# Four instead of five inner tiles on the unnormalized hidden state in five feed-forward layers, and the normalized input made in two lots of four

## What was changed

Three tables of constants change; no function is edited. `UNITS` goes from 5 to 4: tile 4 of the five FFNs is multiplied with u instead of v. `GAINED` makes the first four gained tiles in step 0 (before: two in step 0, two in step 1). `SPLIT_U` makes u in step 2 (d = 0 to 3) and step 3 (d = 4 to 7) instead of two, three and three in steps 2, 3 and 4. Since the ada counter runs from step `UNITS` on, each of these FFNs counts two grains more (0.72 of a piece).

```
 LINEAR = [("f2", 0), ("f1", 1), ("f2", 1), ("f3", 0), ("f3", 1)]
-UNITS = 5
+UNITS = 4
 TE = T + 2
 V_STEP = 320
 
-GAINED = {0: (0, 1), 1: (2, 3), 2: (4, 5, 6, 7)}
-SPLIT_U = {2: (0, 1), 3: (2, 3, 4), 4: (5, 6, 7)}
+GAINED = {0: (0, 1, 2, 3), 2: (4, 5, 6, 7)}
+SPLIT_U = {2: (0, 1, 2, 3), 3: (4, 5, 6, 7)}
```

## The computation

```
def rmsnorm(x, gain):
    y = x * rsqrt(mean(x * x, axis=-1) + NORM_EPS)
    return y * gain
def modulate(h, shift, scale):
    return h * (1.0 + scale) + shift
def swiglu(u, wg, wu, wd):
    return (silu(u @ wg) * (u @ wu)) @ wd
...
u = modulate(rmsnorm(h, norm_ffn1[l]), mod[:, :, 0], mod[:, :, 1])
h = h + 0.5 * (1.0 + mod[:, :, 2]) * swiglu(u, ffn1_wg[l], ffn1_wu[l], ffn1_wd[l])
```

## Baseline

| | |
|---|---|
| three runs | 2021.35, 2024.43, 2029.01 us (median 2024.43) |
| the profiled execution: its time, its span | 2034.13 us, 2032.1 us |
| TensorE (PE) busy | 96% of the span |
| VectorE (DVE) busy | 74% |
| ScalarE (ACT) busy | 53% |
| GpSimd (POOL) busy | 10% |
| mean granted TensorE clock | 0.992 |

### Profiler output for the unedited kernel

The page is one execution under the profiler, slowest core; times in us unless marked ns, Lnnn a source line. Parts: engine busy times, 40 slices in busy tenths (PEclk is TensorE's granted clock), DMA queues, the critical chain, the costliest instruction groups (busy, mean ns, idle before and its releaser), DMA issues.

```text
span 2032.1 us, 38097 instructions
## 1 busy us (share of the span) xinstructions
PE 1951.7 (96%) x15882; PEld 1906.7 (94%) x15882; DVE 1497.5 (74%) x2274; ACT 1068.5 (53%) x1708; POOL 199.8 (10%) x199
## 2 busy tenths in 40 slices
PE   6999999999999999999999989998999999999998
PEld 6999899899999999999899989998999899989998
DVE  6777877787777677878776767778767778777553
ACT  4554655474446444663654455454644455547453
POOL 3100012120001000022200010001200100012000
PEclk9999999999999999999999999999999999999999
DMA  9678655557785776755567856466577765455552
GB/s 369 235 283 322 241 214 190 206 190 268 275 295 203 254 287 243 252 182 210 218 235 254 306 188 213 169 231 232 185 260 272 272 206 194 179 184 184 187 191 104
DMA packets 83836, 466.38 MB, mean 230 GB/s; under 512 B 9425, under 2 KB 9553, under 8 KB 44497
## 3 DMA queue, kind: packets, MB, share of 16 engines
q1 hardware_dynamic: 48544, 334.98, 45.8%
q10 hardware_dynamic: 35120, 128.99, 17.8%
HBM read 462.88 MB, written 1.05 MB: 228 GB/s over the span
## 4 chain that ended last, share of the span: by engine, by line
PE 56%; DVE 8%; ACT 4%; issue 1%; POOL 0%; DVEq 0%; ACTq 0%
PE bank L729 55%; DVE low L1872 3%; ACT high L1313 1%; DVE ada_ring L1847 1%; DVE u_split L1923 1%; PE bank L1114 1%; DVE region L2355 0%; ACT full L1439 0%; DVE region L2406 0%; DVE rope_t L2037 0%; DVE sil L2042 0%; ACT L1447 0%; DVE tmp L1893 0%; ACT sil L1447 0%; DVE v L1916 0%
## 5 line engine op out<-in xcount | busy, mean ns | idle before, releaser
L1872 DVE TENSOR_TENSOR low<-ring,high 128x1024 fp32r<-128x1024 f32 x616 | 752.6, 1233 | 322.2 <-issue 201.3
L729 PE MATMUL bank<-u_split,high 128*128 128x256 f32 x5664 | 749.1, 282 | 17.9 <-DVE u_split L1923 16.4
L729 PEld LDWEIGHTS bank<-u_split,high 128*128 128x128 f32 x5664 | 699.0, 189 | 27.0 <-DVE u_split L1923 19.0
L1313 ACT ACTIVATE high<-ring 128x1024 fp32r<-128x1024 f32 x616 | 618.0, 1044 | 77.4 <-PE bank L729 60.8
L729 PE MATMUL bank<-u_split,low 128*128 128x256 f32 (+1 forms) x2832 | 414.5, 280 | 1.4 <-DVE low L1872 1.4
L729 PEld LDWEIGHTS bank<-u_split,low 128*128 128x128 f32 (+1 forms) x2832 | 366.3, 188 | 2.4 <-DVE low L1872 2.0
L1847 DVE SCALAR_TENSOR_TENSOR ada_ring<-ada_ring,cond 128x1024 f32<-128x1024 f32 x242 | 300.2, 1240 | 7.0 <-DMA ada_ring<-ada 7.0
L729 PE MATMUL bank<-hid,high 128*128 128x256 f32 x2112 | 273.4, 280 | 1.0 <-ACT high L1313 0.9
L729 PEld LDWEIGHTS bank<-hid,high 128*128 128x128 f32 x2112 | 257.5, 189 | 1.4 <-ACT high L1313 1.4
L1499 ACT ACTIVATE sil<-bank 128x256 f32<-128x256 f32 x107 | 41.0, 383 | 208.6 <-PE bank L729 207.7
L729 PE MATMUL bank<-hid,low 128*128 128x256 f32 x1056 | 150.0, 280 | 0.0
(11 more groups left out here) (234 smaller groups left out, 2109.8 us busy)
## 6 DMA issues: line engine op xcount, KB each, us to landing
ring<-stream SPq DMA_DIRECT2D x302, 1024.0 KB, 5.6
ada_ring<-ada ACTq DMA_DIRECT2D x240, 512.0 KB, 4.7
region<-ada SPq DMA_DIRECT2D x6, 1024.0 KB, 12.4
ring<-stream SPq DMA_DIRECT2D x4, 640.0 KB, 4.4
region<-na_bias ACTq DMA_DIRECT2D x2, 1024.0 KB, 5.7
ring<-stream SPq DMA_DIRECT2D x4, 512.0 KB, 4.4
cst<-const SPq DMA_DIRECT2D x1, 1600.0 KB, 9.8
region<-ada ACTq DMA_DIRECT2D x1, 1024.0 KB, 7.6
```

Of the source, the lines that this page charges most:

```text
L729: return pe.e.matmul(out, lhs, rhs, start=start, stop=stop, skip_group_check=True)
L1313: act.e.activation(hi, src, ACT.Copy).then_inc(*act.done(("high", n)))
L1872: dve.e.tensor_tensor(lo, src, hi.bitcast(F32), ALU.subtract).then_inc(*dve.done(("low", n)))
```

## On the chip

Run time stayed within half a per cent, up by 0.35%.

The changed kernel takes 2027.26 us (median of 20 runs, 2022.86 to 2042.41), the kernel before 2022.47 (20 runs, 2012.99 to 2032.05). The ratio is 1.0035 with a 95% interval of 1.0019 to 1.0051, so the change costs 7.1 us (3.8 to 10.3). The two medians alone are 4.8 us apart; the ratio is worked out over all runs, and the text goes by it. The profiled execution of the changed kernel took 2037.6 us.

What follows compares the result with a forecast made beforehand. The prediction took TensorE, busy 96% of the span, as the bound. Wait +8.75, clock +4.3 and ada counter -4.5 made +8.5 us on a median of 2024.43: 2033 us, range 2026 to 2043.

Steps and rivals of the forecast that it cites:

- the mixers: Three ada pieces fewer in all in the mixers, under TensorE's cover: 0, at best -3.7 us.
- The wait for u: At tile 4 of each of five FFNs, TensorE waits 2.76 us for u where it waited 0.49.
- net loss: Later tile 4 less its cheaper matmuls: 1.75 us for each FFN, five times, +8.75 us.
- the cheaper tile: Tile 4 on u takes 5.44 us instead of 5.80 on v, 0.36 us gained in each of five FFNs.
- the line for u: The profile's total of TensorE waits for u (L1923), 16.4 us, was to grow by about 11 us.
- The clock: After each of five waits at tile 4, a half chance of a 1.7 us clock fall: +4.3 us, bounds 0 and 8.5.
- What the ada counter gives back: Shifted ada pieces shorten stalls of 0.92 and 2.29 us around the start of ("f1", 1), with a clock fall: -4.5 us.
- the far bound: The most the ada counter was to give back, with all of the stalls gone: -4.9 us.
- The remaining stall: TensorE's stall before ("f1", 1) shrinks from 2.29 us to 0.4, too short for a clock fall.

Runs made afterwards that it cites:

- e1: The changed kernel with the ada counter running from step 5 on, as before the change; 1.0069 against the kernel before.
- e4: The changed kernel with u's four tiles ahead of the second weight grain in step 3, on ScalarE and VectorE; 1.0031 against the kernel before.
- e7: e4 with VectorE's low parts of u also ahead of the first weight grain in step 3; 1.0020 against the kernel before.
- e10: The changed kernel, unchanged, measured again; 1.0029 against the kernel before.
- e12: The changed kernel, unchanged, a single run for one more profile; 2046.71 us.
- e2: The kernel before with the changed kernel's ada counter, running from step 4 on; 1.0005 against the kernel before.
- e11: The kernel before, unchanged, a single run for one more profile; 2031.73 us.
- e3: The kernel before with u made in two lots of four, tile 5 still the first on u; 1.0016 against the kernel before.
- e5: e3 with the ada counter from step 4 in ("f2", 0), step 6 in ("f1", 1), step 5 elsewhere; 0.9996 against the kernel before.
- e6: e3 with the ada counter of e2, from step 4 in all five FFNs; 1.0002 against the kernel before.
- e8: e7 with the ada counter of e5; 1.0016 against the kernel before.

## Review

### Why the prediction was right, step by step

**Time.** 2033 predicted, 2027.26 measured, inside 2026 to 2043 and near its low end. Part of the distance is the base: the three runs that the sum was added to had a median of 2024.43, all 20 have 2022.47. As a difference, +8.5 was predicted and +7.1 measured (3.8 to 10.3). That they lie so close is in part luck: one term was left out (the mixers, below), and the terms as measured add up to more than the total shows.

**The wait for u: right.** The start of tile 4 came within 0.01 us of the forecast. The 2.76 us count from the moment when the next matmul could have started; the profile's idle time counts from the end of the last one and is 2.58 to 2.61 in all 20 FFNs of the changed kernel and e1, which is the same wait. (By the first count the old wait was 0.65, not 0.49; the net loss is worked out from starts and isn't touched by this.) The scalings on L2037 went from 25 to 20, as forecast. The net loss for one FFN is 173.96 - 172.22 = 1.74 at the pace that the rows came from (1.75 predicted) and 180.13 - 178.17 = 1.96 at the other. The rest is the gain of the cheaper tile: the earlier trace rows stand in the one FFN of that profile that ran at 113 ns, and I took its 5.44 us for all. At 118 ns a tile costs 5.65, and against 5.80 with 258 columns the gain is 0.15, not 0.36. A mean net loss of 1.85 makes 9.3 instead of 8.75. e4 and e7 show the cause: what is taken out of VectorE's queue ahead of u comes off the wait, the first weight grain in full (1.2 us), the second with 0.45 us, since VectorE then idles 0.58 us for silu (e7). The prediction began from the 16.4 us of waits on the line for u; only two waits at tile 5, 1.03 us, stand in it, and the line was forecast to grow by 11 us and didn't, because the new waits bear another name.

**The clock: right as a chance.** Of the 20 waits of 2.6 us in four profiles the clock fell after 11: two in the changed kernel's first profile, three each in e1, e10 and e12. The prediction had a half. After waits of 1.37 and 0.93 it fell in none of 15. At 113 ns a fall cost 1.6 us (175.56 - 173.96), at 118 once 1.3 (181.45 - 180.13) and once 2.8; the mean of the eight that can be measured is 1.7. Five times 0.55 times 1.7 makes 4.7; 4.3 predicted.

**What the ada counter gives back: right, and a little small.** e1 and the changed kernel differ in the counter alone, and at equal pace their ("f2", 0) differ by 4.9 us; -4.5 predicted, -4.9 was the far bound. Other pairs give from 4.0 and 4.6 (e2 against the two profiles of the kernel before at 113 ns) to 5.7 (192.5 in e11, set to 118 ns throughout, against 188.8, less the 1.96 for the wait). Only with the lots of four and no wait is it small: 187.39 in e3 against 186.13 in e5. The mechanism holds: with the old pattern VectorE waits for the load of the ada piece ahead of the add of d = 3, in e11 for 3.88 us with a stall of 2.81 behind it, in e3 for only 1.75 with a stall of 1.08. Why the load came sooner in e3 is not shown:

```profile
579.25 1.23 DVE L1847 SCALAR_TENSOR_TENSOR ada_ring<-ada_ring,cond 128x1024 f32<-128x1024 f32 x1 [3.88 <-DMA ada_ring<-ada]
```

```profile
576.74 1.23 DVE L1847 SCALAR_TENSOR_TENSOR ada_ring<-ada_ring,cond 128x1024 f32<-128x1024 f32 x1 [1.75 <-DMA ada_ring<-ada]
```

With the new pattern this wait is in none of the profiles. The remaining stall that I put at 0.4 us is 0 at 118 ns and 0.94 to 1.31 at 113.

**The mixers: the step that failed.** I put the shifted ada pieces under TensorE's cover there: cost 0, at best a gain. They cost 1.1 + 1.2 = 2.3 us of waits in ("m1", 1). The whole mixer, with all its matmuls set to one pace, went from 216.1, 217.7 and 216.0 us to 218.7, 218.8 and 217.2, that is by 1.6. A clock fall can come on top: behind the second wait it came in five of six profiles with 2.85 us and in none of seven with 1.5 to 1.73. Fewer pieces in all is not what counts; where in the pattern they fall is, and the two places where TensorE waits for VectorE's low part of a weight were in the trace of before (3.16 and 1.51 us), so there was no cover.

**The sum of what the runs showed.** 9.3 + 4.7 - 4.9 + 2.3 = +11.4, about 1 us above the upper end of the measured interval. For e1 it is 9.3 + 4.7 = +14.0, and 13.9 was measured. The interval there is 8.3 to 19.6, so this agreement proves little. For the kernels without a long wait the same account gives too little: e5 -8.6 against -0.8 (-5.1 to +3.4).

**The same account at one pace.** The totals mix the draws of the pace. To take these out I set all 14 profiled executions to one pace: some 13,600 matmuls in each start 113 or 118 ns behind the last, 4,500 to 9,600 of them 113, and each of those is counted with 4.5 ns more. The lengths that this gives are estimates. They run from the first scaling of ("f2", 0), where the kernels begin to differ, to the end of the program; shown is the difference from the mean of the three profiles of the kernel before (1620.4, 1623.2 and 1622.4 us), in us, beside what was expected and measured for the whole:

```
                  equal pace            expected      measured
changed kernel    +8.1, +10.9, +9.9     +8.5          +7.1 (3.8 to 10.3)
e1                +14.2                 +10 to +16    +13.9 (8.3 to 19.6)
e2                -2.7                  -2.6          +1.0 (-4.2 to +6.5)
e3                -9.2                  -2.5          +3.2 (-2.2 to +8.5)
e4                -0.4                  -2            +6.3 (1.8 to 10.9)
e5                -10.0                 -8.4          -0.8 (-5.1 to +3.4)
e6                -7.2                  -6.3          +0.4 (-4.6 to +5.3)
e7                -0.8                  none given    +4.0 (-0.4 to +8.3)
e8                -4.6                  -4.5          +3.2 (-1.6 to +7.9)
```

At one pace the changed kernel (on average +9.6) and e1 to e8 stand within 2 us of what was expected, or in its range, but for e3, which gained more, with its short stall before ("f1", 1). For e7 the account gives 5 x 0.28 - 4.9 + 2.3 = -1.2. So the profiles bear the account out, also for e5, e6 and e8, with the reserve that e1 to e8 have one profile each and the three of the kernel before lie 3 us apart. What it doesn't explain is why the measured totals of e3 to e8 lie above it. The pace could: if the other executions of e5 and e6 had the length of their profile at one pace, some 6,000 of their 13,600 matmuls ran at 113 ns, and some 8,500 in the kernel before beside them (an estimate from the means of the runs). The profiles neither confirm nor exclude this: 36 of 70 FFNs in 14 profiles ran at 113 ns, seven of 15 in the kernel before and seven of 15 in the changed one. With lots of four and no wait, ("f2", 0) ran at 118 ns and ("f1", 1) at 113 in all three profiles (e3, e5, e6); in the kernel before, ("f1", 1) ran at 118 in all three. So the odds may differ by kernel and place; one profile for each run is too few to say. This is argued and not shown, and what sets the pace stays open. Nor is the pace the only spread: ahead of the first scaling of ("f2", 0) all kernels do nearly the same, and that stretch lasts from 430.5 to 440.8 us at one pace.

**Which version is best.** None is shown to beat the kernel before. e5 has the shortest stages at equal pace and the lowest of the new medians, 2020.08 against 2020.59, but that is no difference.

### What to carry to other kernels

When a stage hands over from one form of an operand to another at a point without slack, move the point only after writing the new times of the queue that makes the operand; here the two instructions added to it could be counted in the start to 0.01 us, and one weight split put behind them took 1.2 us off the wait. Background work that is dealt out by a counter moves everywhere when a loop bound changes: list where its pieces fall next to each existing wait, not how many there are. Where single runs of one kernel spread over 20 us, compare stages between markers at equal pace before believing a total.

### What the runs showed of the hardware that I had not expected

Matmuls of 128x256 in fp32r run at one of two steady paces, 113 or 118 ns, at a granted clock of 1.00 in both. The pace is taken up at the first matmul on u and was kept to the next stall or the end of the down product in most FFNs. It can change at a short delay too: in ("f2", 0) of the kernel before it went from 113 to 118 ns at a delay of 0.3 us at 587.37, 8 us behind the stall of 0.92, while in e11 it went from 118 to 113 at a stall of 0.55. Eight matmuls ahead of that delay and eight behind it:

```profile
583.53 1.07 PE L729 MATMUL bank<-hid,low 128*128 128x256 f32 x8
...
587.37 2.15 PE L729 MATMUL bank<-hid,high 128*128 128x256 f32 x16
589.36 1.10 PE L729 MATMUL bank<-hid,low 128*128 128x256 f32 x8
```

With 258 columns I saw only 121 ns. Two more columns thus cost 3 or 7.5 ns. The Trainium skill's page "TensorE: Matmul & The Clock Gate", section "Back-to-back issue gap", gives 0.8 ns for them by its formula, but as the gap of an isolated matmul; of a stream of weight loads and matmuls, as here, it says that both set the spacing, so the prediction held the formula against a case that it isn't meant for. The rows decide, and the page has no second pace at the full clock.
